# Earlier block copies in differential attention, and memory's last scores between the merge gates

### Which function is being tuned?

```python
# attention B: two softmaxes per head, one subtracted from the other, then a norm
s = einsum('bhrqd,bhrkd->bhrqk', q, k) * scale
p = softmax(where(mask, s, -inf))
a = p[:, :, 0] - lam * p[:, :, 1]
do = rms(einsum('bhqk,bhkd->bhqd', a, v), diff_subln) * (1.0 - lam_init)
diff_out = do.reshape(B, S, DIFF_V_W) @ diff_w_o
# attention C: 256 memory tokens, 4 heads
p = softmax(einsum('bshd,bmhd->bhsm', mq, mk) / sqrt(MEM_DH))
mem_out = einsum('bhsm,bmhd->bshd', p, mv).reshape(B, S, MEM_Q_W) @ mem_w_o
# merge
g = sigmoid(gates + b_gate).reshape(B, S, N_BRANCHES, D_MODEL)
merged = g[:, :, 0] * ret_out + g[:, :, 1] * diff_out + g[:, :, 2] * mem_out
x = x + merged @ w_out
```

### What does the change do?

In `Diff.dve` the copies of a finished block come first in their pair. The reduction of a query-and-key tile (`summed`) moves from the end of its own pair to the next pair, behind the copies. The outputs of a block come three pairs after its last pair instead of two, except after the block before a block of two pairs, whose outputs stay two pairs on but come after the copies. In `Mem` the last three score groups leave the loop's end, on TensorE and ScalarE; they now stand in `Out2` behind the gates 0, 2 and 4 of the first column block. The first of `Out2`'s weight loads starts four tiles earlier. The buffers of the gates are put in another order, so that the first ones are free earlier, and their waits are adapted. SyncE's and GpSimd's order of work stays otherwise.

```diff
--- before.py
+++ after.py
@@ -1431,21 +1431,23 @@
         for I in range(160):
             if I == 128:
                 mem.dve_rows(e)
+            f, before = self.filler(I), self.filler(I - 1) if I > 0 else None
+            if self.last(I):
+                self.copies(e, I)
+            if before and not before[2]:
+                self.summed(e, before[0], before[1])
             if I >= 1 and self.last(I - 1):
                 self.sums(e, self.block(I - 1))
-            if I >= 2 and self.last(I - 2):
-                self.outs(e, self.block(I - 2))
-            if self.last(I):
-                self.copies(e, I)
-            f = self.filler(I)
             if f and f[2]:
                 self.keep_v(e, f[0], f[1])
+            if I >= 2 and self.last(I - 2) and self.last(I):
+                self.outs(e, self.block(I - 2))
+            if I >= 3 and self.last(I - 3) and not self.last(I - 1):
+                self.outs(e, self.block(I - 3))
             if self.last(I):
                 self.merged(e, I)
             if f and f[2]:
                 self.scaled(e, f[0], f[1])
-            elif f:
-                self.summed(e, f[0], f[1])
         self.sums(e, 31)
         self.outs(e, 31)
 
@@ -1670,8 +1672,6 @@
                         self.folded(e, 2 * (t - 4) + i)
             if t >= 3:
                 self.scores(e, t - 3)
-        for t in range(13, NT):
-            self.scores(e, t)
 
     def act_rows(self, e):
         k = self.k
@@ -1726,8 +1726,6 @@
                 self.act_vals(e)
             if t >= 3:
                 self.act_exp(e, t - 3)
-        for t in range(13, NT):
-            self.act_exp(e, t)
 
     def dve_queries(self, e, t):
         k = self.k
@@ -1819,9 +1817,11 @@
             if t == 2:
                 e.wait_ge(k.sem("m_pv"), 2)
                 self.loads.start(e, 7)
+            if t == 8:
+                e.wait_ge(k.sem("m_pw"), 8)
+                out2.loads.start(e, 0)
             if t == 12:
                 e.wait_ge(k.sem("m_pw"), 16)
-                out2.loads.start(e, 0)
                 out2.loads.start(e, 1)
         e.wait_ge(k.sem("m_p"), 32)
         out2.loads.start(e, 2)
@@ -1880,9 +1880,10 @@
 class Out2:
 
 
+
     def __init__(self, k, mem):
         self.k, self.mem = k, mem
-        self.TH = [k.f32("AR", (i + 2) % 8 * 2048, [128, 512]) for i in range(8)]
+        self.TH = [k.f32("AR", (4, 5, 6, 7, 2, 3, 0, 1)[i] * 2048, [128, 512]) for i in range(8)]
         self.TF = [[k.f32("AR", 16384 + i * 4096 + b * 2048, [128, 512]) for b in range(2)] for i in range(2)]
         S8 = SLOT_BYTES
         ring = [3 * S8, 4 * S8, 2 * S8, 5 * S8]
@@ -1893,7 +1894,7 @@
         k, q = self.k, d * 8 + tb * 2 + b
         w = self.loads.tile(d, [128, 24, 128])
         if q < 4:
-            e.wait_ge(k.sem("m_qb"), 32)
+            e.wait_ge(k.sem("m_qb"), 30 + q // 2 * 2)
         else:
             e.wait_ge(k.sem("p_t"), q - 3)
         for kk in range(8):
@@ -1929,6 +1930,8 @@
             for tb in range(4):
                 for b in range(2):
                     self.gate(e, d, tb, b)
+                    if d == 0 and (tb, b) in ((0, 0), (1, 0), (2, 0)):
+                        self.mem.scores(e, 13 + tb)
             for tb in range(4):
                 for b in range(2):
                     self.out(e, d, tb, b)
@@ -1941,11 +1944,21 @@
                     q = d * 8 + tb * 2 + b
                     if q >= 8:
                         e.wait_ge(k.sem("p_v"), q - 7)
-                    if q == 6:
+                    if q == 0:
+                        e.wait_ge(k.sem("m_pw"), 16)
+                    elif q == 2:
+                        e.wait_ge(k.sem("m_qt2"), 80)
+                    elif q == 3:
+                        e.wait_ge(k.sem("m_qt0"), 96)
+                    elif q == 4:
+                        e.wait_ge(k.sem("m_s"), 64)
+                    elif q == 6:
                         e.wait_ge(k.sem("m_pb"), 16)
                     e.wait_ge(k.sem("p_g"), q + 1)
                     e.activation(self.TH[q % 8], k.ps[q % 4], AF.Tanh, bias=k.bgh[:, 8 + 8 * b + d:9 + 8 * b + d], scale=0.5
                                  ).then_inc(k.sem("p_t"), 1)
+                    if d == 0 and (tb, b) in ((0, 0), (1, 0), (2, 0)):
+                        self.mem.act_exp(e, 13 + tb)
 
     def dve(self, e):
         k = self.k
```

### What does the profiler show before the change?

The page is one execution under the profiler, slowest core; times in us unless marked ns, Lnnn a source line. Parts: engine busy times, 40 slices in busy tenths (PEclk is TensorE's granted clock), DMA queues, the critical chain, the costliest instruction groups (busy, mean ns, idle before and its releaser), DMA issues.

```text
span 2501.8 us, 39644 instructions; the slowest of 8 cores (2463.7 to 2501.8 us)
## 1 busy us (share of the span) xinstructions
PE 2311.1 (92%) x12976; PEld 1118.8 (45%) x12976; DVE 1198.3 (48%) x2103; ACT 889.4 (36%) x1540; POOL 589.1 (24%) x927
## 2 busy tenths in 40 slices
PE   4999999999999999997888887887999989999998
PEld 2444444444444444544455554543444434444443
DVE  3654433565656562333666666453221444333346
ACT  4311111245555451224666667755112211111113
POOL 3000000111111111443565555221343210000002
PEclk9999999999999999998999999998999989999999
DMA  9521332564252323223131114498113792320303
GB/s 219 80 29 23 51 51 32 128 125 74 37 87 41 64 49 56 43 43 62 27 50 27 27 26 89 68 129 127 26 26 47 127 163 35 51 45 7 51 4 132
DMA packets 264500, 161.23 MB, mean 64 GB/s; under 512 B 179696, under 2 KB 254832, under 8 KB 264176
## 3 DMA queue, kind: packets, MB, share of 16 engines
q0 software_dynamic: 76176, 76.58, 20.8%
q1 hardware_dynamic: 184528, 69.02, 14.5%
q10 hardware_dynamic: 3600, 13.11, 2.0%
HBM read 175.48 MB, written 16.78 MB: 77 GB/s over the span
## 4 chain that ended last, share of the span: by engine, by line
PE 73%; DVE 7%; DMA 7%; issue 4%; POOL 3%; ACT 3%; DVEq 2%; SPq 1%; ACTq 0%; POOLq 0%
PE pp L510 12%; PE pp L518 12%; PE pp L537 12%; PE pp L773 8%; PE pp L1900 4%; PE pp L1014 4%; PE pp L769 4%; PE pp L1239 3%; DMA sb_AR<-xs 2%; PE pp L1922 2%; PE pp L1920 2%; DMA sb_AR<-sb_AR 2%; PE pp L998 2%; PE pp L1290 2%; PE pp L1595 1%
## 5 line engine op out<-in xcount | busy, mean ns | idle before, releaser
L573 ACT ACTIVATE sb_AR<-pp 128x512 f32<-128x512 f32 x176 | 105.1, 597 | 754.0 <-PE pp L510 753.9
L510 PE MATMUL pp<-sb_HT,sb_W 128*128 128x512 bf16 x1408 | 334.6, 381 | 15.8 <-DMA sb_W<-ffn_gu 11.7
L518 PE MATMUL pp<-sb_HT,sb_W 128*128 128x512 bf16 x1408 | 335.6, 381 | 5.1 <-DVE sb_X L2030 5.1
L537 PE MATMUL pp<-sb_W,sb_MT 128*128 128x512 bf16 x1408 | 315.8, 379 | 5.2 <-DVE sb_X L630 3.0
L624 DVE TENSOR_TENSOR sb_MT<-sb_AR,pp 128x512 bf16<-128x512 f32 x176 | 121.0, 687 | 415.1 <-PE pp L518 413.5
L1326 ACT ACTIVATE sb_W<-pp 128x1024 bf16<-128x1024 f32 (+1 forms) x320 | 265.5, 905 | 58.0 <-PE pp L1268 37.2
L630 DVE SCALAR_TENSOR_TENSOR sb_X<-pp,sb_X 128x512 f32<-128x512 f32 x384 | 259.5, 690 | 52.9 <-PE pp L537 52.8
L773 PE MATMUL pp<-sb_W,sb_HT 128*128 128x512 bf16 x1024 | 231.9, 380 | 0.0
L510 PEld LDWEIGHTS pp<-sb_HT,sb_W 128*128 128x128 bf16 x1408 | 137.9, 98 | 183.0 <-issue 19.2
L518 PEld LDWEIGHTS pp<-sb_HT,sb_W 128*128 128x128 bf16 x1408 | 138.4, 98 | 173.7 <-issue 9.5
L537 PEld LDWEIGHTS pp<-sb_W,sb_MT 128*128 128x128 bf16 x1408 | 135.6, 98 | 177.9 <-issue 19.8
(11 more groups left out here) (173 smaller groups left out, 3042.1 us busy)
## 6 DMA issues: line engine op xcount, KB each, us to landing
sb_W<-out POOLq DMA_DIRECT2D x16, 768.0 KB, 7.5
sb_W<-ffn_g POOLq DMA_DIRECT2D x10, 1024.0 KB, 11.7
sb_W<-ffn_u POOLq DMA_DIRECT2D x10, 1024.0 KB, 15.0
sb_W<-ffn_d POOLq DMA_DIRECT2D x10, 1024.0 KB, 10.9
xs<-sb_X SPq DMA_DIRECT2D x16, 512.0 KB, 3.8
y<-sb_MT SPq DMA_DIRECT2D x16, 512.0 KB, 2.7
sb_AR<-xs ACTq DMA_DIRECT2D x13, 512.0 KB, 12.6
sb_X<-x ACTq DMA_DIRECT2D x12, 512.0 KB, 10.6
```

The costliest lines, as they stand in the source:

```text
L510: ins = e.matmul(ps[u % 2], wg[:, kk, c * 128:(c + 1) * 128], k.HT[:, kk, tb * 512:(tb + 1) * 512], start=kk == 0, stop=kk == 7)
L518: ins = e.matmul(ps[2 + u % 2], wu[:, kk, c * 128:(c + 1) * 128], k.HT[:, kk, tb * 512:(tb + 1) * 512], start=kk == 0, stop=kk == 7)
L537: ins = e.matmul(ps[4 + o % 4], self.AT[p % 2][:, c, j // 2 * 128:(j // 2 + 1) * 128], wd[:, c, j % 2 * 512:(j % 2 + 1) * 512], start=c == ...
```

### How long did it take before?

| | before |
|---|---|
| time, median of 3 runs (lowest to highest) | 2504.06 us (2499.42 to 2653.96) |
| the profiled execution: its time, and span of its slowest core | 2503.69 us, 2501.8 us |
| spans of the 8 cores | 2463.7 to 2501.8 us |
| granted TensorE clock of the cores | 0.979 to 0.984 |
| TensorE busy (PE) | 2311.1 us (92%) |
| VectorE busy (DVE) | 1198.3 us (48%) |
| ScalarE busy (ACT) | 889.4 us (36%) |
| GpSimd busy (POOL) | 589.1 us (24%) |
| chain of waits that ended last | PE 73%, DVE 7%, DMA 7%, issue 4%, POOL 3%, ACT 3% |

### What happened to the run time?

Change in run time: -1.5%.

| | before | after |
|---|---|---|
| time, median of 4 (lowest to highest) | 2501.74 us (2489.97 to 2653.96) | 2459.61 us (2451.39 to 2464.12) |
| ratio to before, 95% interval | | 0.9845 [0.9808, 0.9882] |
| the profiled execution: its time, span of its slowest core | 2503.69, 2501.8 us | 2464.12, 2462.3 us |
| spans of the 8 cores | 2463.7 to 2501.8 us | 2433.3 to 2462.3 us |
| chain of waits: PE, DVE | 73%, 7% | 78%, 4% |

The account below looks back on a forecast made before the run. The prediction took TensorE to bound the kernel where the change acts. It summed 15 us from attention and 13 from memory to 28 us off 2504, or 2476 us, range 2458 to 2494.

Parts of the forecast that it names:

- within 2% of before: Whole kernel: the time after the change stays within 2% of the time before; chance 0.90.
- the attention term: Attention stage: copies first after most blocks let TensorE wait less for VectorE; about 15 us gained.
- The failed step: Attention stage: putting VectorE's block copy first removes some 20 of 30 us of value products' waits; a quarter comes back.
- the part that the prediction named only as a risk: Attention stage: outputs issued a pair later could hold SyncE's queue, the query transposes and so the projections.
- the scaling with its wait for GpSimd: Attention stage: where the pair before held value columns, their scaling stays ahead of the copy, so some waiting remains.
- A quarter of what is removed comes back as waits for ScalarE's exponentials: Attention stage: a quarter of the removed copy waits returns as exponential waits, since ScalarE is itself busy 315 us.
- Memory, 13 us forecast: Memory's end: 22 us less 3 of scores and 5 of waiting, less 1 for delayed transposes; about 13 us gained.
- the mechanism: Memory's end: weight loads slow the transposes; an earlier load lands them sooner, and five gates of 1.73 us stand between scores.
- 5 us of waiting at the last transpose: Memory's end: the last transpose still meets the loads of 1715, so perhaps 5 us of waiting stay.
- 1 us of cost for the earlier load: Memory: the weight load moved four query tiles ahead delays transposes, costing 1 us.
- The strongest way to a slower kernel: Attention and memory: late outputs hold SyncE's queue, early load stalls queries; some 10 us lost, 2514 us; given little chance.

### Why the prediction came out right, and where a step of it failed

The time, 2459.61 us, lies in the forecast range of 2458 to 2494, at its lower edge, and within 2% of before as forecast. The forecast was 28 us; the ratio 0.9845 [0.9808, 0.9882] means about 39. So the sum was 11 us short: some 6 us are memory's, some 5 us lie outside the two stages that were summed and aren't clear of the noise, and the attention term hit its size by luck. The main cause, shown by runs of each part alone: the new order of VectorE in the attention stage takes that stage from 472.8 to 457.8 us, and the memory part takes memory with the first eight gates from 129.3 to 110.4 us (medians of the 8 cores). With the attention part alone the kernel took 2481.8 us (ratio 0.9944), with the memory part alone 2481.89 us (0.9947).

**Attention, 15 us forecast, 15.0 measured: the size was right, the reason was not.** The failed step is that VectorE's copy of a finished block, put first in its pair, removes some 20 of the 30 us that TensorE waits for these copies, and that three quarters of this are gained. With the copies first and nothing else changed, these waits did fall by 20.9 us (29.7 to 8.8), yet the stage fell by only 5.4, as projections now waited 19.8 us instead of 6.9 for the copies of value tiles. The sum has no term for that wait. What carries most of the gain is the part that the prediction named only as a risk, VectorE's outputs one pair later and behind the value tile's copy: alone it takes the stage to 461.0 us, 11.8 less. Added last, to a kernel with every other move, the pair of delay is worth 10.2 us (468.0 to 457.8); the other moves together are worth 4.8 us without it and about 3 with it. In the whole change the copies' waits fell by 11, not 20. The timeline of the kernel before shows why the outputs matter. At the end of a block of two pairs, VectorE's outputs (L1425) wait for GpSimd's power (L1485), the copies (L1393) stand behind them, and the value products (L1290) wait 2.99 us (slowest core):

```profile
1220.68 1.01 POOL L1485 TENSOR_TENSOR sb_small<-sb_small,sb_half 128x4 f32<-128x4 f32 x1
...
1221.87 1.32 DVE L1425 SCALAR_TENSOR_TENSOR sb_AR<-sb_X,sb_small,sb_AR 128x128 bf16<-128x128 f32 x4 [0.82 <-POOL sb_small L1485]
...
1223.42 1.37 DVE L1393 COPY sb_X<-pp 128x390 f32<-128x390 f32 x3 [0.24 <-issue]
...
1224.13 2.05 PE L1290 MATMUL pp<-sb_AR,sb_W 128*128 128x130 bf16 x16 [2.99 <-DVE sb_X L1393]
```

VectorE is behind by the wait for the power and the outputs themselves. With only the outputs moved, its waits for that power fell from 46.2 to 24.1 us on one core. Two pairs after a block, they also stand ahead of a reduction and of the value tile's copy, whose PSUM bank the next projection needs. Moving only the block's copy forward leaves that. With the whole change except for the outputs, which stayed two pairs on, the stage took 468.0 us and waited 26.9 us for value tiles. The outputs a pair later, behind that copy, close this hole. A smaller one opens: after blocks of four pairs the wait for copies grew from 1.03 to 2.62 us in the changed kernel, where the outputs (1228.16) and the tile's scaling (from 1230.96), which waits 1.47 us for GpSimd, run before the copies (slowest core):

```profile
1228.16 1.32 DVE L1425 SCALAR_TENSOR_TENSOR sb_AR<-sb_X,sb_small,sb_AR 128x128 bf16<-128x128 f32 x4 [0.46 <-POOL sb_small L1487]
...
1230.96 0.39 DVE L1359 TENSOR_TENSOR sb_AR<-sb_AR,sb_small 128x192 f32<-128x192 f32 x1 [1.47 <-POOL sb_small L1472]
...
1232.18 1.37 DVE L1393 COPY sb_X<-pp 128x390 f32<-128x390 f32 x3
...
1232.90 2.05 PE L1290 MATMUL pp<-sb_AR,sb_W 128*128 128x130 bf16 x16 [2.62 <-DVE sb_X L1393]
```

Five such waits are 13.1 of the 18.6 us that remain. The prediction had said that the scaling with its wait for GpSimd would still stand ahead of some copies, and that step held. No part of the change makes the longer wait by itself: it is 0.56 us with only the outputs moved, at most 1.03 with only the copies first, and gone with the copies first and the reduction later. Which pair of moves brings it wasn't run.

The Trainium skill, page "PSUM — Partial Sum Buffer", section "Engine vs sequencer instructions", says that the queues of ScalarE, VectorE and GpSimd are strictly first in, first out. The trace agrees: with the outputs two pairs on and all else changed, the copy of the value tile stayed behind outputs that waited 1.68 us for GpSimd.

**A quarter of what is removed comes back as waits for ScalarE's exponentials: no.** They were 33.8 us before and 34.2 after, and between 33.5 and 34.2 in every order tried.

**Memory, 13 us forecast, 18.9 measured: the mechanism was right, two terms were too cautious.** The mechanism was that the last three groups of scores wait for transposes that are slow beside weight loads, that a load started earlier lets them land sooner, and that gates fill the rest. The prediction kept 5 us of waiting at the last transpose, which it expected to meet the next loads, and 1 us of cost for the earlier load. On seven of eight cores no wait was left from the last looped scores to the first output product, and the first gates and scores ran back to back; only the slowest core kept one of 5.44 us. There the last transpose was issued 0.5 us behind the next weight load and took 12.8 us to land; on the other seven it was issued 0.1 to 0.5 us ahead of that load and took 3.2 to 8.0. So the kept 5 us are real where this narrow race is lost, and nothing in the change makes sure that it is won. The earlier load cost nothing that shows: from memory's first query product to the end of tile 12's scores the slowest core took 94.9 us before and 94.5 after. That the load's place is what speeds the transposes was shown by moving it back in the changed kernel: the waits returned (2.74 and 7.38 us on one core) and the stretch took 121.9 us. So 11.5 us hang on the load's place and 7.4 are gained by the gates between the scores without it; the load moved alone wasn't run.

The Trainium skill, page "DMA: Bandwidth & Descriptors", section "Issuing engines are not separate DMA queues", says that transfers run on the same 16 DMA engines and interleave, whichever engine started them. The trace agrees: with SyncE's transposes and GpSimd's weight loads in one stretch, a transpose issued at 1706.02 us released its scores only at 1719.45 before the change. On the same core, transposes of the same size issued from 1675 to 1697 us, ahead of these loads, took 3.1 us to land (median).

**The strongest way to a slower kernel** (late outputs hold SyncE's queue and so the transposes and projections behind it, the early load stalls memory's queries, 2514 us) didn't happen. TensorE's only waits for a DMA in the attention stage are those for a weight load, about 3 us before and after, none is for a transpose, and memory's queries took no longer.

**The rest of the 39 us.** The two stages make 34, which lies within the interval of 29 to 48 us, so a rest isn't clear of the noise. The time is that of the slowest core, and in the profiled execution before this core spent 545.3 us from the output product to the end, after the change 532.9, where most cores of both spent 524.5. There VectorE waits for the reload of the residual (27.0 us on that core before, 19.7 after; about 4.4 on cores with 524.5). This varies from core to core: 550.0 us on one core with the memory part alone, 551.5 on one with only the copies first, and 524.5 on all eight with only the outputs moved. It isn't laid at the change. What decides which core is hit wasn't tried.

### What carries over to other kernels?

When one in-order engine serves several consumers, moving the operation that shows the longest wait hands the wait to the next one in the queue; look first for the instruction that itself waits on a third engine (here 1.7 us for GpSimd's power) and place it behind everything that the bottleneck needs, even if nobody waits for its result. Small latency-bound transfers at a stage's end should not share their time with the next stage's bulk loads: start one load as soon as its buffer is free, and put independent matmuls of the next stage between the last dependent ones, with their output buffers ordered by when each comes free. Check such a gain with a stage table over all cores, since the slowest core's time mixes in waits of other stages. Run each part of a change alone even when the forecast came true: here the expected size came from a part that had been counted as a risk.

### What did the runs show of the hardware?

On the slowest core before the change, transposes of memory's query tiles took 3.1 us (median) to land from 1675 to 1697 us, and the last three, issued from 1706 to 1727 us beside 768 KB weight loads, took 13.2, 12.6 and 5.6 us. Half a microsecond in the order of issue counts. Three of the profiled kernels start the first gate load early and have gates between the scores: the changed one, the memory part alone, and the outputs two pairs on. On their 24 cores, four last transposes were issued more than 0.2 us behind a load; these took 11.2 to 14.1 us, and TensorE waited 2.9 to 7.6 us for them. The other twenty took 3.2 to 8.0 us, and TensorE waited for none of them. A wait removed isn't worth exactly its length, as TensorE's busy time for the same matmuls moves too. With only the outputs moved TensorE's waits in the attention stage fell by 8.9 us and the stage by 11.8, as its busy time fell by 3.3. With only the copies first the waits fell by 6.7 us and the stage by 5.4, as its busy time rose by 1.4. What moved the busy time isn't shown: the score matmuls took some 361 ns in the mean in each of these kernels and before. The granted clock of the stage was 0.94 to 0.96 in all kernels. At memory's end in the kernel before, eight score matmuls took 1.86 us after a wait of 9.66 us, and 1.04 after none. The Trainium skill, page "TensorE: Matmul & The Clock Gate", section "What's actually happening", says that the throttled clock is the default and activity releases it; the trace agrees with these two numbers: the granted clock of that stretch, as a share of the full 2.4 GHz, was 0.56 before (1713 to 1735 us of the slowest core), close to the lower level of 1.2 GHz, and 1.00 after (1690 to 1712 us of a core that no longer waited).
